# Rotary partners by transfer, and modulation rows turned whole, in a one-layer diffusion-transformer kernel

### What does this kernel compute?

```
sh1, sc1, g1, sh2, sc2, g2 = split(silu(cond) @ w_ada + b_ada, 6)     # 48 chunks of 128, two conditions
h = rms_norm(x) * (1 + sc1) + sh1
[q | k | v | conv_in] = h @ w_in
q, k = rms_norm(q), rms_norm(k)                                       # per head of 64
rotary on latent q and k, per 32 features of a head:                  # t1, t2: 16 features each
    [t1*cos - t2*sin, t2*cos + t1*sin]
windowed attention with sinks; conv branch: GLU, 31 taps, LayerNorm, swish, projection
x = x + g1 * (concat(attn, conv) @ w_out)
x = x + g2 * PEER(rms_norm(x) * (1 + sc2) + sh2)                      # 16384 experts, the long part
```

### What does the change do?

Three things are changed. The rotary partners are no longer made by TensorE: behind a block, ScalarE issues eight transfers that move 16 partitions each (32 KB), and VectorE multiplies what they brought by a sine table that now holds the sign. The 6 middle modulation groups are turned by four full 128x128 transposes each; ScalarE sums the four parts by activations that accumulate over four elements, with a quarter of the bias in each (8 activations a group instead of 4). The constants lose the 128x128 rotary matrix.

```diff
+PARTNER_RUNS = P // (HD // 4)
-TURN_IN = {7: 0, 10: 1, 11: 2}
+PARTNERS_BEHIND = {6: 0, 9: 1, 10: 2, 12: 3, 13: 4}
...
+            def mid_turn(rows_, b):
+
+                for j in range(ADA_G):
+                    last = pe.transpose(psum[:, b, j * P:(j + 1) * P], rows_[:, j * P:(j + 1) * P], ident)
+                return last
...
-            def rotate(c, turns):
-                pe.wait_ge(znorm, c + 1)
-                pe.wait_ge(mod_set, GROUPS1 + turns)
-                if c:
-                    pe.wait_ge(rot_read, c)
-                pe.matmul(psum[:, 6, :], con[:, C_ROT:C_ROT + P], z[:, c, 0:T_L], start=True, stop=True).then_inc(rot_done, 1)
...
-                        if t == 1:
-                            rotate(QK - 2, N_MID - 1)
...
-                        if c == 2 and b in TURN_IN:
-                            rotate(TURN_IN[b], sum(at < b for at in MID_TURN))
...
-                    rots = sum(at <= b for at in TURN_IN)
-                    if rots and b < N_IN - 1:
-                        pe.wait_ge(rot_read, rots)
-                    ada_turn(modrow[1][:, MID_TURN[b] % 2], mid_bank(b), 0).then_inc(ada_tp, 1)
+                    mid_turn(modrow[1][:, MID_TURN[b] % 2], mid_bank(b)).then_inc(ada_tp, 1)
...
-            rotate(QK - 1, N_MID - 1)
...
             pe.wait_ge(znorm, QK)
-            pe.wait_ge(rot_read, QK)
...
+            def fetch_partners(c):
+
+                act.wait_ge(znorm, c + 1)
+                if c >= 2:
+                    act.wait_ge(qk_ready, c - 1)
+                run = HD // 4
+                for r in range(PARTNER_RUNS):
+                    act.dma_start(rope[run * r:run * (r + 1), c % 2, 1, :], z[run * (r ^ 1):run * (r ^ 1) + run, c, 0:T_L]).then_inc(partners_in[c % 2], 16)
+
...
+                    act.wait_ge(quarter_set, 1)
                     for j in range(ADA_G):
                         col = M_G1 + ADA_G * g + j
-                        last = act.activation(mod[:, col, :], psum[:, mid_bank(b), 2 * j:2 * j + 2], ACT.Identity, bias=V(V_BADA + col))
+                        parts = psum[:, mid_bank(b), j * P:(j + 1) * P].rearrange("p (g r) -> p r g", r=COLS)
+                        for k in range(2):
+                            last = act.activation(parts[:, k, :], parts[:, k, :], ACT.Identity, bias=quarter_bias[:, col:col + 1], accum_out=mod[:, col, k:k + 1])
...
+                if b in PARTNERS_BEHIND:
+                    fetch_partners(PARTNERS_BEHIND[b])
...
             def place_turn(c):
-                v.wait_ge(rot_done, c + 1)
-                v.tensor_tensor(rope[:, c % 2, 1, :], psum[:, 6, :], con[:, C_SIN:C_SIN + T_L], ALU.mult).then_inc(rot_read, 1)
+                v.wait_ge(partners_in[c % 2], 16 * PARTNER_RUNS * (c // 2 + 1))
+                v.tensor_tensor(rope[:, c % 2, 1, :], rope[:, c % 2, 1, :], con[:, C_SIN:C_SIN + T_L], ALU.mult).then_inc(turned_by_sin, 1)
                 settle()
-                v.wait_ge(rot_read, c + 1)
+                v.wait_ge(turned_by_sin, c + 1)
                 v.tensor_tensor(z[:, c, 0:T_L], rope[:, c % 2, 0, :], rope[:, c % 2, 1, :], ALU.add).then_inc(qk_ready, 1)
```

More of the change, by code:

```diff
@@ L123 @@
 V_END = V_SINK + HEADS
-C_ID, C_SEL, C_ROT, C_MASK, C_IOTA, C_SUM, C_COS, C_SIN, C_AT = 0, 128, 130, 258, 898, 1026, 1028, 1540, 2052
+C_ID, C_SEL, C_MASK, C_IOTA, C_SUM, C_COS, C_SIN, C_AT = 0, 128, 130, 770, 898, 900, 1412, 1924
 C_END = C_AT + CAND
@@ L203, in build @@
         warm = sb("warm", [P, 1])
+        quarter_bias = sb("quarter_bias", [P, 48])
         ixr = sb("ixr", [P, 2, 8], U32)
@@ L292, in build @@
         ld_vec = sem("ld_vec"); ld_x = sem("ld_x"); ld_con = sem("ld_con"); ld_sel = sem("ld_sel"); ld_key = sem("ld_key"); cond_zero = sem("cond_zero"); ones_set = sem("ones_set"); cond_set = sem("cond_set")
-        mod_set = sem("mod_set"); row_copied = sem("row_copied"); ada_tp = sem("ada_tp"); blk_done = sem("blk_done")
+        mod_set = sem("mod_set"); quarter_set = sem("quarter_set"); row_copied = sem("row_copied"); ada_tp = sem("ada_tp"); blk_done = sem("blk_done")
         squares = sem("squares"); sums = sem("sums"); sums_read = sem("sums_read"); inverse = sem("inverse"); root = sem("root"); piled = sem("piled"); x_squared = sem("x_squared")
         scaled = sem("scaled"); h_ready = sem("h_ready"); lin_act = sem("lin_act"); lin_dve = sem("lin_dve"); spread = sem("spread")
-        znorm = sem("znorm"); rd_set = sem("rd_set"); rd_turned = sem("rd_turned"); rd_laid = sem("rd_laid"); root_summed = sem("root_summed"); root_inverse = sem("root_inverse"); rooted = sem("rooted"); rot_done = sem("rot_done"); rot_read = sem("rot_read"); qk_ready = sem("qk_ready"); sc_done = sem("sc_done")
+        znorm = sem("znorm"); rd_set = sem("rd_set"); rd_turned = sem("rd_turned"); rd_laid = sem("rd_laid"); root_summed = sem("root_summed"); root_inverse = sem("root_inverse"); rooted = sem("rooted"); partners_in = [sem("partners_in0"), sem("partners_in1")]; turned_by_sin = sem("turned_by_sin"); qk_ready = sem("qk_ready"); sc_done = sem("sc_done")
         sc_read = sem("sc_read"); mx_ready = sem("mx_ready"); ex_done = sem("ex_done"); p_ready = sem("p_ready"); tp_done = sem("tp_done")
@@ L373, in _ @@
             sp.dma_start(x[:], x_in).then_inc(ld_x, 16)
-            sp.dma_start(con[:, 0:C_ROT], consts[:, 0:C_ROT]).then_inc(ld_sel, 16)
+            sp.dma_start(con[:, 0:C_MASK], consts[:, 0:C_MASK]).then_inc(ld_sel, 16)
             for j in range(1, N_LEAD):
@@ L379, in _ @@
                 sp.dma_start(ring[:, at % RING], wblk[at]).then_inc(ring_in[at % RING], 16)
-            for dst, src in ((con[:, C_ROT:], consts[:, C_ROT:]), (kc, kctx), (vc, vctx)):
+            for dst, src in ((con[:, C_MASK:], consts[:, C_MASK:]), (kc, kctx), (vc, vctx)):
                 sp.dma_start(dst, src).then_inc(ld_con, 16)
@@ L1838, in _ @@
             pool.memset(ones[:], 1.0).then_inc(ones_set, 1)
+            pool.wait_ge(ld_vec, 16)
+            pool.tensor_scalar(quarter_bias[:], V(V_BADA, 48), 0.25, None, ALU.mult).then_inc(quarter_set, 1)
             def look_up(i, order, hit_early, hit_late, half_early, half_late):
@@ L1951, in constants @@
     quarter = HD // 4
[L1952 to L1958, removed]
     q, k = np.arange(P)[:, None], np.arange(P)[None, :]
@@ L1971, in constants @@
     con[:, C_COS:C_COS + T_L] = np.cos(ang)
-    con[:, C_SIN:C_SIN + T_L] = np.sin(ang)
+    first = (np.arange(P) % (2 * quarter) < quarter)[:, None]
+    con[:, C_SIN:C_SIN + T_L] = np.where(first, -np.sin(ang), np.sin(ang))
     return con
```

### Where does the old version spend its time?

The page is one execution under the profiler, slowest core; times in us unless marked ns, Lnnn a source line. Parts: engine busy times, 40 slices in busy tenths (PEclk is TensorE's granted clock), DMA queues, the critical chain, the costliest instruction groups (busy, mean ns, idle before and its releaser), DMA issues.

```text
span 1733.9 us, 29686 instructions
## 1 busy us (share of the span) xinstructions
PE 1656.7 (96%) x9219; PEld 1388.4 (80%) x9219; DVE 1554.1 (90%) x3207; ACT 865.3 (50%) x2431; POOL 653.9 (38%) x644
## 2 busy tenths in 40 slices
PE   6999989999947999999999999999999999999997
PEld 4566658866636888899998899999989999998896
DVE  3887863499999998999999999999999999999998
ACT  3222583337788994444444444444444444444444
POOL 0000000044558993444444444344444444444442
PEclk9999999999978999999999999999999999999999
DMA  9343202211136779999999999999999999999996
GB/s 358 123 147 120 74 4 85 74 49 61 49 122 206 201 222 349 401 396 403 412 394 393 404 406 397 410 403 401 404 396 397 398 412 389 401 402 404 391 395 216
DMA packets 129315, 505.90 MB, mean 292 GB/s; under 512 B 9184, under 2 KB 64096, under 8 KB 79968
## 3 DMA queue, kind: packets, MB, share of 16 engines
q0 software_dynamic: 36864, 268.45, 38.4%
q1 hardware_dynamic: 92096, 236.49, 36.8%
q10 hardware_dynamic: 288, 0.13, 0.0%
HBM read 477.18 MB, written 25.10 MB: 290 GB/s over the span
## 4 chain that ended last, share of the span: by engine, by line
DVE 36%; DMA 22%; issue 19%; PE 17%; ACT 2%; POOL 1%; DVEq 1%; SPq 0%; POOLq 0%; ACTq 0%
DMA slab<-table,ixr 21%; DVE slab L1755 9%; PE psum L501 7%; DVE slab L1705 5%; DVE ulo L1646 5%; PE psum L739 3%; DVE slab L1745 3%; DVE vlo L1732 2%; DVE slab L1709 2%; DVE slab L1740 2%; PE psum L502 2%; DVE wlo L1728 1%; POOL slab L1886 1%; DVE slab L1560 1%; DMA slab<-wblk 1%
## 5 line engine op out<-in xcount | busy, mean ns | idle before, releaser
L1886 POOL DMA_INDIRECT slab<-table,ixr x256 | 422.0, 1649 | 605.1 <-DVE slab L1755 554.2
L851 PE MATMUL psum<-hhi,uhi 128*128 128x384 f32 x1008 | 339.1, 336 | 2.4 <-issue 2.1
L851 PE MATMUL psum<-hhi,ulo 128*128 128x384 f32 x1008 | 338.2, 335 | 0.0
L851 PE MATMUL psum<-hlo,uhi 128*128 128x384 f32 x1008 | 337.6, 335 | 0.0
L1755 DVE SCALAR_TENSOR_TENSOR slab<-slab,cf 128x1024 f32<-128x1024 f32 x252 | 323.2, 1282 | 15.4 <-DVE slab L1755 1.6
L1745 DVE SCALAR_TENSOR_TENSOR slab<-slab,h2tok 128x1024 f32<-128x1024 f32 x256 | 312.0, 1219 | 27.5 <-DMA slab<-table,ixr 27.3
L865 PE MATMUL psum<-vhi,whi 128*128 128x512 f32 x762 | 297.6, 391 | 3.1 <-DVE wlo L1728 3.1
L865 PE MATMUL psum<-vhi,wlo 128*128 128x512 f32 x762 | 300.0, 394 | 0.0
L865 PE MATMUL psum<-vlo,whi 128*128 128x512 f32 x762 | 299.8, 393 | 0.0
L501 PE MATMUL psum<-slab 128*128 128x512 f32 x464 | 239.1, 597 | 2.9 <-ACT slab L932 1.7
L1206 ACT CAST whi<-slab 128x384 fp32r<-128x384 f32 x127 | 65.3, 514 | 307.1 <-DVE slab L1740 307.1
(11 more groups left out here) (243 smaller groups left out, 2775.4 us busy)
## 6 DMA issues: line engine op xcount, KB each, us to landing
slab<-ublk SPq DMA_DIRECT2D x64, 1024.0 KB, 9.2
slab<-vtab SPq DMA_DIRECT2D x63, 1024.0 KB, 9.0
slab<-wblk SPq DMA_DIRECT2D x90, 512.0 KB, 4.5
g_dram<-slab SPq DMA_DIRECT2D x11, 1984.0 KB, 9.2
slab<-g_dram SPq DMA_DIRECT2D x31, 704.0 KB, 8.8
slab<-table,ixr POOLq DMA_INDIRECT x256, 10.1
slab<-slab SPq DMA_DIRECT2D x42, 64.0 KB, 10.8
x<-x_in SPq DMA_DIRECT2D x1, 2560.0 KB, 9.8
```

The costliest lines, as they stand in the source:

```text
L851: last = pe.matmul(psum[:, b, 0:ND], w[:, c, :], m[:, c, :], start=(m_ == 0), stop=(m_ == 3 * DC - 1))
L1886: pool.indirect_dma_start(out=rows[:, sl % GR, :], out_offset=None, in_=table, in_offset=bass.IndirectOffsetOnAxis(ap=ixr[:, half, half_co ...
```

### How fast was the old version?

| | before |
|---|---|
| time, median of 3 runs | 1734.19 us (1733.57 to 1737.68) |
| profiled execution, its own time | 1735.71 us |
| its span | 1733.9 us |
| PE busy | 1656.7 us (96%) |
| DVE busy | 1554.1 us (90%) |
| ACT busy | 865.3 us (50%) |
| stretch 60 to 93 us | PE 33.00 of 33.00, DVE 32.93, ACT 5.73 |
| stretch 93 to 130 us | PE 37.00 of 37.00, DVE 32.64, ACT 10.74 |
| stretch 130 to 175 us | PE 45.00 of 45.00, DVE 36.18, ACT 10.53 |
| stretch 175 to 190 us | PE 13.56 of 15.00, DVE 13.09, ACT 3.47 |

### What did the forecast say?

TensorE was taken to set the pace from 60 to 175 us, with its 4.5 us saving used up by late transfers; +3.8 us plus some half a microsecond for a lower clock gave 1738.5 us, range 1733.5 to 1743.0.

### Did it help?

Change in run time: +0.62%.

| | before | changed |
|---|---|---|
| time, median | 1732.22 us of 6 runs (1727.98 to 1737.68) | 1742.33 us of 6 runs (1741.0 to 1747.28) |
| ratio | | 1.0062, 95% interval 1.0040 to 1.0084 |
| profiled execution, its own time | 1735.71 us | 1741.0 us |
| its span | 1733.9 us | 1739.2 us |
| start of the last join | 188.45 us | 198.82 us |

The changed kernel is 10.1 us slower by the medians. The two profiled executions differ by 5.3 us in time and by 9.2 us at the start of the output projection. Between that point and the end the changed kernel's profiled execution was 3.9 us quicker, in instructions that the change does not touch: 1456.0 against 1459.8 us. The runs of one kernel spread by 6 to 10 us, so the place of the loss is read from the trace and its size over the whole from the medians.

A forecast was written before the change was run, and what follows sets the result against it.

The forecast's parts named there:

- the latency of the rotary transfers of the last two query blocks: Near the end, block 3's transfers use up the 4.5 us saved; block 4's take 4.9 us where the rotation took 1.1.
- TensorE sets the pace, and what it drops shortens the stretch by some 4.5 us: Between 60 and 175 us, three rotations and five turns dropped by TensorE save 5.1 us at most, some 4.5 with overlap.
- VectorE follows as far: VectorE waits for TensorE at each norm, so it is free for block 3's join at about 174.5 us, not 178.98.
- Eight transfers take 4.9 us from the first issue to the last landing: For a late block, seven issues of 0.45 us on ScalarE's sequencer plus a landing of 1.7 us make 4.9 us.
- The join of block 3 starts where it did before, near 180 us: Block 3's transfers issue only behind ScalarE's root for block 4, so its join starts near 180 us; 4.5 us used up.
- The last join moves from 188.45 to about 192 us: Block 4's eight transfers, with nothing left to hide them, delay the last join and the attention behind it: +3.8 us.
- A lower clock of TensorE after the longer gap costs half a microsecond more: After the longer gap near the last join, matmuls at a lower clock add some half a microsecond.
- The strongest way to the other side, issues far cheaper than 0.45 us,: Eight transfers land in about 2.2 us; block 3 saves 2.7 us, block 4 costs 1.1; kernel ends near 1732.5 us.

### Why was the prediction right in its sign and short in its size?

The prediction was 1738.5 us, within 1733.5 to 1743.0, with "within 0.3%" the likeliest (0.62) and slower by over 0.3% at 0.34. Measured were 1742.33 us against 1732.22, slower by 0.62%. The time lies inside the range, near its upper end; the class that was held the likeliest did not come. Part of this is luck. The forecast was +4.3 us on a kernel before of 1734.19 us (three runs), and the change cost 10.1 us, more than twice that; the six runs of the kernel before gave 1732.22, and on the old 1734.19 the same 10.1 us would have ended at 1744.3, outside the range.

The main cause of the slowdown is the one that was named, the latency of the rotary transfers of the last two query blocks (3 and 4). VectorE joins a block with its rotary partners, and these two joins stand in the line that leads to the attention. Ahead of them ScalarE's sequencer issues eight transfers one after the other, and VectorE waits 8.47 and 5.77 us where it had waited 1.04 and 0.49 for TensorE. With just these two blocks' partners made by TensorE again (and its rotary matrix back among the constants), and everything else of the change kept, the kernel took 1725.85 us, 16.5 us under the changed one, and the last join came 14.3 us earlier, counted from VectorE's first gate product as all the leads below are.

**TensorE sets the pace, and what it drops shortens the stretch by some 4.5 us.** TensorE held to it: its first value products start at 174.16 us before and 170.24 us in the changed kernel, counted from VectorE's first gate product 120.7 and 116.4 us, so 4.3 us earlier. The turned rows alone brought the last join 1.8 us forward, about the 5 x 0.39 us that five turns of modulation rows save (0.95 us each before, 0.56 as transposes), and three rotations less brought 2.6 more.

**VectorE follows as far.** This step failed. VectorE was free for the join of block 3 at 178.98 us before and at 185.10 - 8.47 = 176.63 us in the changed kernel, from the first gate product 125.5 and 122.8 us: 2.8 us earlier, not 4.5. Up to that join it had waited 10.9 us for TensorE, mostly at its norms; in the changed kernel it no longer does, but waits 4.44, 3.20 and 2.64 us for the transfers of the first three joins, and most of its old slack went there. With the last two blocks back on TensorE these three waits were 4.15, 3.39 and 1.97 us and the lead 3.6, so their lengths vary. The step is 1.7 us short.

**Eight transfers take 4.9 us from the first issue to the last landing.** The form was right and both sizes were too small. Eight issues in a row start 0.63 to 0.67 us apart in the mean, not 0.45, so the last starts 4.4 to 4.7 us after the first instead of 3.15; and the last one is in after 3.69 us for block 3 and 2.02 us for block 4, not 1.7. The waits became 8.47 us and, counted from the norm's end, 6.5 us. Of the 1.6 us by which block 4's eight were longer than foreseen, 1.3 are the issues and 0.3 the landing; of block 3's 3.5, 1.5 are the issues and 2.0 the landing. Both figures had been taken from one store of the outputs to memory. The other seven transfers of block 3 landed in 1.97 to 2.20 us; the eighth was issued within half a microsecond of a load of weights (181.28 us) and one of keys (181.84 us). That its 3.69 us is due to those loads was not tested by itself.

That the issues are the larger part was shown by sending as many bytes in two transfers of 64 partitions, which bring other rows than the partners: 1737.32 us, with waits of 3.01 and 2.23 us in place of 8.47 and 5.77. The Trainium skill, DMA: Bandwidth & Descriptors, section "Issuing engines are not separate DMA queues", says that the time to initiate a transfer is usually small relative to the transfer itself. For one transfer of block 4 the trace has 0.61 us of issue against 2.0 us to its landing, which is not small; for eight in a row the issues add up and the landings overlap, so that the last issue starts 4.43 us after the first and its landing takes 2.02. The same page of the Trainium skill, section "Rules for kernel authors", advises joining many small transfers into one large one, and the trace agrees: waits of 3.01 and 2.23 us.

**The join of block 3 starts where it did before, near 180 us.** It started at 185.10 us, 4.7 us later counted from the first gate product. The order behind it was read correctly: the transfers are issued only behind ScalarE's root for block 4. Issued ahead of it, they let the join start at 179.36 us and the last one 5.75 us earlier. But the kernel's time fell only to 1740.65 us.

**The last join moves from 188.45 to about 192 us.** It moved to 198.82 us. Of the 6.2 us that were missing at that point, counted from the first gate product (10.0 measured against 3.8), 1.7 are VectorE's smaller lead, 3.0 the wait of block 3 (8.47 us, where 180.0 - 174.5 = 5.5 were foreseen) and 1.6 that of block 4 (6.5 against 4.9), 6.3 in sum.

**A lower clock of TensorE after the longer gap costs half a microsecond more.** It cost nothing more; a little came back. These matmuls ran at half clock before the change too. TensorE in the kernel before, first the second group of score matmuls, then the first sums of the conv branch:

```profile
190.76 2.93 PE L653 MATMUL psum<-slab 64*128 64x256 f32 x16 [0.30 <-DVE mx L1421]
193.62 2.07 PE L692 MATMUL psum<-slab,ones 128*128 128x512 f32 x2
```

In the changed kernel, the same two:

```profile
200.90 2.93 PE L648 MATMUL psum<-slab 64*128 64x256 f32 x16 [7.31 <-DVE mx L1430]
203.76 1.29 PE L687 MATMUL psum<-slab,ones 128*128 128x512 f32 x2
```

The scores take 2.93 us in both, and the first sums 2.07 and 1.29: the clock came back sooner behind the longer gap, at 204.1 us or 5.3 us after the last join, where it was 196.0 us or 7.5 before. From the last join to the mean of the conv branch's LayerNorm it is 11.04 us before and 9.84 in the changed kernel.

**The strongest way to the other side, issues far cheaper than 0.45 us,** did not come; they are dearer. The part of the computation that could make the kernel faster was there all the same, in the turned rows (1729.81 us alone) and in the first three rotations.

### What carries over to other kernels?

Price a string of small transfers by the number of issues in a row on one sequencer, and not by bytes: here 0.63 to 0.67 us from one issue to the next, for transfers of 32 KB (an issue of 128 KB held the sequencer as long, 0.607 us), plus 2.0 to 3.7 us from the start of the last issue to its landing. Ask for each of several like operations how much slack stands behind it: the first three of the five rotations were worth moving to transfers (2.6 us at the last join), and the last two, with the attention waiting behind them, cost 14.3 us, where VectorE waited 0.27 and 0.49 us for TensorE's rotations. When an engine's waits for one partner vanish, look at what it waits for next before counting the partner's gain as its own.

### What did the runs show of the hardware that was not expected?

**TensorE's clock makes 2.7 us of difference between two of these kernels.** With the partners of blocks 3 and 4 back on TensorE, the granted clock stayed at its upper level through the scores. TensorE's timeline in that kernel, the same scores and conv sums as in the section before:

```profile
184.77 1.58 PE L658 MATMUL psum<-slab 64*128 64x256 f32 x16 [0.57 <-DVE mx L1448]
186.28 1.12 PE L697 MATMUL psum<-slab,ones 128*128 128x512 f32 x2
```

The scores take 1.58 us instead of 2.93 and the first sums 1.12 instead of 2.07, and from the last join to the mean of the conv branch's LayerNorm it is 8.3 us, against 11.04 before. The granted clock by stretch (us, PE busy, PEld, DVE, ACT, POOL, then the clock as a share of 2.4 GHz, the share of the transfer engines, GB/s) in the kernel before, in the one with the turned rows alone, and in the one with blocks 3 and 4 on TensorE:

```profile
190.00:195.00 5.00, 4.70 (x24) 3.29 (x21) 3.79 (x19) 1.75 (x9) 0.00 (x0) 0.50 0.26 105
...
185.00:190.00 5.00, 3.87 (x25) 2.99 (x24) 3.58 (x15) 3.38 (x14) 0.00 (x0) 0.66 0.61 252
...
185.00:190.00 5.00, 5.00 (x29) 3.24 (x28) 3.50 (x17) 3.46 (x15) 0.00 (x0) 1.00 0.09 36
```

The length of TensorE's pauses ahead of these scores does not tell the three apart: 0.61, 0.83 and 0.30 us in the kernel before, 0.96, 0.83 and 0.30 with the turned rows alone, and 0.96, 0.83 and 0.57 where the clock stayed up. In the kernel before it fell at 189.1 us, with no pause longer than 0.83 us ahead of that. Why it fell in two of them and not in the third stays open, and each was profiled once. With the turned rows alone it was back sooner, and the stretch from the last join to the mean was 9.5 us. In the changed kernel:

```profile
190.00:200.00 10.00, 1.22 (x8) 0.93 (x8) 4.06 (x6) 1.28 (x1) 0.00 (x0) 0.50 0.12 26
200.00:205.00 5.00, 4.10 (x19) 3.05 (x20) 3.90 (x19) 1.75 (x9) 0.00 (x0) 0.59 0.00 0
```

TensorE was idle for 10.83 us from 181.5 us on. The clock is at 1.2 GHz (0.50) from 190 to 200 us, and between 200 and 205 it comes back. The Trainium skill, TensorE: Matmul & The Clock Gate, Part 1, describes a gate that halves the clock after idle time. The trace of the changed kernel agrees, with 0.50 behind those 10.83 us. In the kernel with two wide transfers and in the one with block 3 fetched first, the half clock fell on the conv sums as well, and from the last join to the mean was 11.3 us in both; that is 1.4 us of what the earlier join had brought. The gain of 7 us in the kernel with blocks 3 and 4 on TensorE is thus more than its work saved: in its trace, 4.3 us at the last join and 2.7 behind it, where the clock differed.

**A transfer's issue costs no less for fewer bytes.** The 32 KB transfers between partitions took 0.61 us (median) of the issuing sequencer, those of 128 KB in the kernel with two of them 0.607 us, and the 64 KB stores to memory 0.37 and 0.44 us in the changed kernel:

```profile
267.13 0.37 ACTq L1035 DMA_DIRECT2D o_k<-slab  x1
...
267.55 0.44 ACTq L1036 DMA_DIRECT2D o_v<-slab  x1
```

Whether the kind of destination, the shape or what else is in flight makes the difference was not tried.
